# Up projection with weights unsplit and stationary on two column tiles, down projection unsplit on two column tiles

### What is the reference?

```python
D_MODEL, SEQ, D_FF, FFN_CONV = 1024, 512, 2816, 3     # batch 1, depth 1, everything float32

def reference(x, ...):
    h = x
    n = rms_norm(h, norm1_w[l])
    proj = n @ w_in[l]                                # 1024 -> 9248 columns
    ...                                               # chunked state space branch y_a, gated spatial branch y_b
    h = h + (g_a * p_a + g_b * p_b) @ w_out[l]
    n = rms_norm(h, norm2_w[l])
    up = causal_dwconv(n @ w_up[l], conv_f_w[l], conv_f_b[l])   # 1024 -> 5632, 3 taps over places
    a_up, v_up = jnp.split(up, 2, axis=-1)
    h = h + (jax.nn.silu(a_up) * v_up) @ w_down[l]    # 2816 -> 1024
    return rms_norm(h, final_norm_w)
```

### What does the change do?

The up projection no longer splits its weights. A raw 128 x 64 block of the unit is the stationary operand and the 66 rows move, in float32; two column tiles write channels 0 to 63 and 64 to 127 of a block to the two halves of the PSUM partitions. The result has channels on partitions, so the transposes of it are gone. The scale of each row, until now applied by ScalarE on the way out of PSUM, is broadcast over partitions by one matmul (`rows2`) and multiplied by VectorE. The down projection also takes the raw weights in float32, moving, with the unsplit product stationary: one 128-channel half of the unit's contraction goes to PSUM partitions 0 to 63, the other to 64 to 127. The two halves are added at the end as before. ScalarE and VectorE split units only up to 51. In the last unit the columns come as in all down units.

```diff
-        o1 = KF * 2 * OWN
-        both = t1h[:, 0:o1].rearrange("p (k r) -> p k r", k=KF)
-        mh, ml = kr(t1h, o1, KD), kr(t1l, o1, KD)
-        o2 = o1 + KD * ROWS
-        nh, nl = kr(t1h, o2, KD), kr(t1l, o2, KD)
+        fdn = flat_xs[:, 0:KF * OWN].rearrange("p (k r) -> p k r", k=KF)
+        mh, ml = kr(t1h, 0, KD), kr(t1l, 0, KD)
+        n2 = lambda k: (stage, cpre)[k // 4][:, k % 4, :]
...
-        ups = flat_xw[0:ROWS, 0:2 * W].rearrange("p (a n) -> p a n", a=2)
+        scaled = flat_xw[:, 0:2 * 4 * ROWS].rearrange("p (b f r) -> p b f r", b=2, f=4)
+        row_scale = flat_xw[:, 2 * 4 * ROWS:2 * 4 * ROWS + ROWS]
+        row_diag = flat_xw[0:ROWS, 2 * 4 * ROWS + ROWS:2 * 4 * ROWS + 2 * ROWS]
...
+        up_bank = lambda i: narrow[:, NARROW.index(f"up{i}") % 2, :]
...
             def product(i):
 
                 pool.wait_ge(f_silu, i + 1)
-                G.tensor_tensor(fs[:, i % 2, :, :], cv[:, i % 2, 0:2, :], cv[:, i % 2, 2:4, :],
+                G.tensor_tensor(fdn[:, 2 * i:2 * i + 2, :], cv[:, i % 2, 0:2, :], cv[:, i % 2, 2:4, :],
                                 ALU.mult).then_inc(f_prod, 1)
-                pool.wait_ge(f_prod, i + 1)
-                fhi = both[:, 2 * i:2 * i + 2, 0:OWN]
-                st.link(G.tensor_copy(fhi, fs[:, i % 2, :, :]))
-                G.tensor_tensor(both[:, 2 * i:2 * i + 2, OWN:2 * OWN], fs[:, i % 2, :, :], fhi.bitcast(F32),
-                                ALU.subtract).then_inc(f_lo, 1)
-
-            for i in range(2, FG):
-                if i == 2:
-                    product(0)
-                product(i - 1)
-            product(FG - 1)
+
+            for i in range(FG):
+                product(i)
             root(rsy[0:OWN, 4:5], msy[0:OWN, 4:5], OWN)
...
-                while nxt[0] <= min(last, NU - 1):
+                while nxt[0] <= min(last, U_UP - 1):
...
-            def split_h(c, buf):
-
-                wait_freed(act, f"h{c}")
-                A(nh[:, 4 * c:4 * c + 4, :], buf[:, :, :], ACT.Copy).then_inc(hn_hi, 1)
+            def square_h(c):
...
                 A(sink, hh[:, c * W:(c + 1) * W], ACT.Square, accum_out=ssq[0:ROWS, 8 + c:9 + c]).then_inc(h_sq, 1)
 
-            hi_to(ENDS["wo0"] + 4)
-            split_h(0, stage)
-            hi_to(ENDS["wo1"] + 4)
-            split_h(1, cpre)
-
-            def up_rows(i):
-
-                wait_end(act, f"up{i}")
-                if i >= 2:
-                    wait_bank(act, f"ut{i - 2}")
-                A(ups[:, i % 2, :], nbank(f"up{i}"), ACT.Copy,
-                  scale=rsy[0:ROWS, 5:6]).then_inc(free_narrow(f"up{i}"), 1)
+            square_h(0)
+            square_h(1)
+            wait_bank(act, "rows2")
+            A(row_scale, bank("rows2")[:, 0:ROWS], ACT.Copy).then_inc(rows_ready, 1)
 
             def silu_up(i):
                 act.wait_ge(f_conv, i + 1)
                 A(cv[:, i % 2, 0:2, :], cv[:, i % 2, 0:2, :], ACT.Silu).then_inc(f_silu, 1)
 
-            hi_to(ENDS["up0"] + 2)
-            act.wait_ge(r2_ready, 1)
             for i in range(FG):
-                e = ENDS[f"up{i}"]
-                hi_to(e + 2)
-                up_rows(i)
-                if i == 2:
-                    silu_up(0)
-                if i >= 2:
-                    hi_to(e + 3)
-                    silu_up(i - 1)
-            hi_to(U_DOWN + 5)
-            silu_up(FG - 1)
-            hi_to(NU - 1)
+                silu_up(i)
...
-                while nxt[0] <= min(last, NU - 1):
+                while nxt[0] <= min(last, U_UP - 1):
...
-            def turned_h(c, buf):
+            def turned_h(c):
                 wait_bank(dve, f"h{c}")
-                V.tensor_tensor(buf[:, :, :], by_row(bank(f"h{c}")), cols(C_N2 + 4 * c, ROWS),
+                V.tensor_tensor((stage, cpre)[c][:, :, :], by_row(bank(f"h{c}")), cols(C_N2 + 4 * c, ROWS),
                                 ALU.mult).then_inc(free_bank(f"h{c}"), 1)
 
-            def turned_h_low(c, buf):
-                dve.wait_ge(hn_hi, c + 1)
-                V.tensor_tensor(nl[:, 4 * c:4 * c + 4, :], buf[:, :, :], nh[:, 4 * c:4 * c + 4, :].bitcast(F32),
-                                ALU.subtract).then_inc(hn_lo, 1)
-
-            lo_to(ENDS["wo0"] + 2)
+            lo_to(U_UP - 1)
             residual(0)
-            turned_h(0, stage)
-            turned_h_low(0, stage)
+            turned_h(0)
             residual(1)
-            lo_to(ENDS["wo1"] + 2)
-            turned_h(1, cpre)
-            turned_h_low(1, cpre)
+            turned_h(1)
             dve.wait_ge(h_sq, 2)
             mean_square(msy[0:ROWS, 3:4], ssq[0:ROWS, 8:9], ssq[0:ROWS, 9:10], D)
-            lo_to(U_UP + 2)
             dve.wait_ge(rst_ready, 4)
-            V.tensor_tensor(rsy[0:ROWS, 5:6], rsy[0:ROWS, 3:4], valid[0:ROWS, NT:NT + 1], ALU.mult).then_inc(r2_ready, 1)
+            st.link(V.tensor_tensor(rsy[0:ROWS, 5:6], rsy[0:ROWS, 3:4], valid[0:ROWS, NT:NT + 1], ALU.mult))
+            V.tensor_scalar(row_diag, ident[0:ROWS, 0:ROWS], rsy[0:ROWS, 5:6], None, ALU.mult).then_inc(r2_ready, 1)
+            dve.wait_ge(rows_ready, 1)
 
             def conv_up(i):
 
-                wait_bank(dve, f"ut{i}")
                 if i >= 2:
                     dve.wait_ge(f_prod, i - 1)
                 halves = lambda ap: ap.rearrange("p (a f) n -> p a f n", a=2)
                 per_channel = lambda c: (par[:, c:c + 2 * KF].rearrange("p (a k) -> p a k", a=2)[:, :, 2 * i:2 * i + 2]
                                          .unsqueeze(3).to_broadcast([P, 2, 2, OWN]))
-                src, dst = halves(by_row(bank(f"ut{i}"))), halves(cv[:, i % 2, :, :])
+                wait_end(dve, f"up{i}")
+                rows = scaled[:, i % 2, :, :]
+                V.tensor_tensor(rows, by_row(up_bank(i)), row_scale.unsqueeze(1).to_broadcast([P, 4, ROWS]),
+                                ALU.mult).then_inc(free_narrow(f"up{i}"), 1)
+                wait_taken(dve, f"up{i}")
+                src, dst = halves(rows), halves(cv[:, i % 2, :, :])
                 near, far = halves(taps_up[:, 0, :, :]), halves(taps_up[:, 1, :, :])
                 tap = lambda n, to: V.tensor_tensor(to, src[:, :, :, n:n + OWN], per_channel(C_CFW + 44 * n), ALU.mult)
                 if i:
                     dve.wait_ge(f_conv, i)
                 own, one = st.mark(tap(2, dst)), st.mark(tap(1, near))
-                tap(0, far).then_inc(free_bank(f"ut{i}"), 1)
+                two = st.mark(tap(0, far))
                 st.wait(own)
                 own = st.mark(V.tensor_tensor(dst, dst, per_channel(C_CFB), ALU.add))
-                wait_freed(dve, f"ut{i}")
+                st.wait(two)
                 st.wait(one)
                 st.link(V.tensor_tensor(near, near, far, ALU.add))
                 st.wait(own)
                 V.tensor_tensor(dst, dst, near, ALU.add).then_inc(f_conv, 1)
 
-            for i in range(2, FG):
-                if i == 2:
-                    lo_to(ENDS["up1"] + 2)
-                    conv_up(0)
-                lo_to(ENDS[f"up{i}"] + 1)
-                conv_up(i - 1)
-            lo_to(U_DOWN + 3)
-            conv_up(FG - 1)
-            lo_to(NU - 1)
+            for i in range(FG):
+                conv_up(i)
             dve.wait_ge(fnw_in, 32)
             for c in range(2):
                 cut = slice(c * W, (c + 1) * W)
...
         for q in range(2):
             quad(U_UP + 2 * q + i if i < 2 else U_UP + 2 * i + q, w_up, 4 * q, cols)
     for d in range(KF // 2):
-        order = (1, 2, 0, 3) if U_DOWN + d == LAST else (1, 0, 2, 3)
-        units[U_DOWN + d] = w_down[2 * d * P:(2 * d + 2) * P].reshape(2, P, 2, W).transpose(order).reshape(P, 4, W)
+        units[U_DOWN + d] = w_down[2 * d * P:(2 * d + 2) * P].reshape(2, P, 2, W).transpose(1, 2, 0, 3).reshape(P, 4, W)
     return units.reshape(NU, P, 4 * W)
 
 

```

More of the change, by code:

```diff
@@ L70 @@
 QUARTERS = slice(0, W), slice(W, 2 * W)
-LAST = NU - 1
 HALVED = NU - 2
@@ L90 @@
     JOBS += [f"st{_j}", f"yd{_j}", f"off{_j}"] + ([f"yt{_j}"] if _j != 2 else [])
-JOBS += ["mix0", "mix1", "yb0", "yb1", "m0", "m1", "h0", "h1"] + [f"ut{i}" for i in range(FG)]
+JOBS += ["mix0", "mix1", "yb0", "yb1", "m0", "m1", "h0", "h1", "rows2"]
 J = {name: n for n, name in enumerate(JOBS)}
-def parts_split(u, half=0):
-    return u + 1 + half + max(0, u - HALVED)
 class Steps:
@@ L238, in build_program @@
         fnw = lambda c: mm_cols[0:ROWS, 0:W] if c else seg[0:ROWS, spare:spare + W]
-        ups = flat_xw[0:ROWS, 0:2 * W].rearrange("p (a n) -> p a n", a=2)
+        scaled = flat_xw[:, 0:2 * 4 * ROWS].rearrange("p (b f r) -> p b f r", b=2, f=4)
+        row_scale = flat_xw[:, 2 * 4 * ROWS:2 * 4 * ROWS + ROWS]
+        row_diag = flat_xw[0:ROWS, 2 * 4 * ROWS + ROWS:2 * 4 * ROWS + 2 * ROWS]
         cv = seg[:, 0:8 * OWN].rearrange("p (b f n) -> p b f n", b=2, f=4)
-        fs = seg[:, 8 * OWN:12 * OWN].rearrange("p (b f n) -> p b f n", b=2, f=2)
```

(71 more changed lines are left out.)

### Where does the old version spend its time?

How to read it: one execution, slowest core, us unless ns; L and a number is a source line. 1 busy time by engine, 2 the same in 40 slices (tenths; PEclk the granted TensorE clock), 3 DMA queues, 4 the chain that set the end, 5 groups by cost and what they waited for, 6 DMA issues and landing times.

```text
span 422.8 us, 4705 instructions; the slowest of 8 cores (418.1 to 422.8 us)
## 1 busy us (share of the span) xinstructions
PE 385.9 (91%) x1760; PEld 259.1 (61%) x1760; DVE 332.2 (79%) x363; ACT 250.9 (59%) x263; POOL 123.1 (29%) x107
## 2 busy tenths in 40 slices
PE   3979999989999999999998799999899898989792
PEld 3757688768778768857654455555555455554461
DVE  1688999974594485488369988398988999999994
ACT  2864369875472283083767568355776766757753
POOL 2210002932407005304213060400002456474730
PEclk9888999999999999999999999999999999999998
DMA  7999432522252061255469999899999989898801
GB/s 104 335 332 346 192 121 99 198 101 99 95 204 95 19 236 62 88 200 198 172 164 297 328 343 333 290 326 317 326 346 325 311 301 320 288 337 301 296 37 25
DMA packets 15575, 94.17 MB, mean 223 GB/s; under 512 B 2089, under 2 KB 2345, under 8 KB 5057
## 3 DMA queue, kind: packets, MB, share of 16 engines
q1 hardware_dynamic: 14733, 91.88, 64.3%
q10 hardware_dynamic: 820, 2.00, 1.9%
HBM read 93.61 MB, written 0.26 MB: 222 GB/s over the span
## 4 chain that ended last, share of the span: by engine, by line
PE 45%; DVE 38%; issue 9%; ACT 3%; DMA 3%; POOL 2%; SPq 1%; ACTq 0%; POOLq 0%; DVEq 0%
DVE wlo L772 19%; PE wide L1189 17%; PE narrow L1207 15%; DVE xs L855 4%; PE wide L1414 3%; DMA raw<-units 3%; PE aux L1347 2%; DVE seg L1116 2%; PE aux L1333 2%; ACT whi L491 1%; DVE xs L785 1%; DVE seg L1127 1%; DVE seg L1122 1%; DVE t1l L827 1%; DVE seg L1125 1%
## 5 line engine op out<-in xcount | busy, mean ns | idle before, releaser
L772 DVE TENSOR_TENSOR wlo<-raw,whi 128x2048 fp32r<-128x2048 f32 (+1 forms) x87 | 195.2, 2273 | 29.3 <-ACT whi L491 29.2
L491 ACT ACTIVATE whi<-raw 128x2048 fp32r<-128x2048 f32 (+1 forms) x85 | 157.7, 1876 | 16.7 <-PE narrow L1207 10.3
L1207 PE MATMUL narrow<-whi,t1h 128*66 128x512 f32 (+1 forms) x192 | 77.6, 404 | 11.1 <-DVE wlo L772 11.1
L1207 PE MATMUL narrow<-wlo,t1h 128*66 128x512 f32 (+1 forms) x192 | 75.5, 393 | 0.0
L1207 PE MATMUL narrow<-whi,t1l 128*66 128x512 f32 (+1 forms) x192 | 75.3, 392 | 0.0
L1189 PE MATMUL wide<-t1h,whi 128*128 128x512 f32 x160 | 67.2, 420 | 6.1 <-DVE t1l L799 3.8
L1189 PE MATMUL wide<-t1h,wlo 128*128 128x512 f32 x160 | 63.8, 399 | 0.0
L1189 PE MATMUL wide<-t1l,whi 128*128 128x512 f32 x160 | 63.8, 399 | 0.0
L1207 PEld LDWEIGHTS narrow<-whi,t1h 128*66 128x66 f32 (+1 forms) x192 | 26.2, 137 | 31.7 <-DVE wlo L772 10.9
L855 DVE SCALAR_TENSOR_TENSOR xs<-wide,par,xs 128x511 f32<-128x511 f32 (+2 forms) x48 | 31.9, 738 | 10.7 <-ACT xs L500 10.7
L1189 PEld LDWEIGHTS wide<-t1h,whi 128*128 128x128 f32 x160 | 31.0, 194 | 13.9 <-issue 5.1
(11 more groups left out here) (245 smaller groups left out, 556.8 us busy)
## 6 DMA issues: line engine op xcount, KB each, us to landing
raw<-units SPq DMA_DIRECT2D x82, 1024.0 KB, 7.2
raw<-units SPq DMA_DIRECT2D x5, 512.0 KB, 8.5
btok<-x_cols SPq DMA_DIRECT2D x4, 256.0 KB, 8.0
seg<-x_cols SPq DMA_DIRECT2D x4, 256.0 KB, 7.8
btok<-ln ACTq DMA_DIRECT2D x2, 512.0 KB, 11.2
raw<-units SPq DMA_DIRECT2D x2, 256.0 KB, 6.7
xs<-spatial ACTq DMA_DIRECT2D x1, 264.0 KB, 6.7
out<-va SPq DMA_DIRECT2D x1, 256.0 KB, 3.0
```

Of the source, the lines that this page charges most:

```text
L491: A(high(u)[:, part], loaded_unit(u)[:, part], ACT.Copy).then_inc(hi_ready, 1)
L772: V.tensor_tensor(unit(u)[:, part], loaded_unit(u)[:, part], high(u)[:, part].bitcast(F32), ALU.subtract).then_inc(lo_ready, 1)
L1207: ins = MM(o, a(kk), weights(u, kk, 0, W, w), start=first and biased is None and kk == 0 and i == 0, stop=last and kk == 3 and i == 2)
```

### What were the times without the change?

| | |
|---|---|
| median of 3 runs | 425.08 us (424.55 to 425.43) |
| the profiled execution's own time | 424.55 us |
| its span, slowest core (all cores 418.1 to 422.8) | 422.8 us |
| busy over the span: TensorE, its weight loads, VectorE, ScalarE, GpSimd | 385.9, 259.1, 332.2, 250.9, 123.1 us |
| HBM read | 93.61 MB, 222 GB/s over the span |
| stretch 300 to 310 us: TensorE, VectorE, ScalarE busy; DMA share; GB/s | 9.13, 9.96, 6.45 us; 1.00; 329 |
| stretch 350 to 360 us: the same | 9.10, 9.96, 5.39 us; 0.92; 315 |
| stretch 390 to 400 us: the same | 7.48, 9.97, 7.59 us; 0.86; 288 |
| stretch 400 to 410 us: the same | 9.85, 10.00, 7.39 us; 0.27; 105 |
| split on VectorE (L772), 128 x 2048, after 280 us | 40 times, mean 2364 ns |
| convolution on VectorE, one group (L1116 x3, L1122, L1125, L1127) | 3 x 409, 414, 436, 425 ns |
| first normalised rows for the up projection (L1089) | ready at 312.4 us |

### What was predicted before the run?

With VectorE off the path, weight transfers were taken as the bound, if TensorE keeps up: 398 us, plus 1.3 us of last passes, 7.7 us of tail and 2.3 us from span to median, about 409 us; range 402 to 427 us.

### Faster or slower?

New time over old: 0.9729, so faster.

| | before | after |
|---|---|---|
| median | 424.81 us (4 runs, 424.52 to 425.43) | 413.25 us (4 runs, 411.79 to 415.16) |
| ratio, 95% interval | | 0.9729 [0.9687, 0.9770] |
| span of the slowest core | 422.8 us (core 3) | 411.5 us (core 1) |
| first to last matmul of the down projection, median of the 8 cores (start of the last record) | 385.3 to 413.1 us | 378.3 to 399.1 us |

The account below looks back on a forecast made before the run.

Parts of the forecast that it names:

- VectorE leaves the path, and the transfers set the bound: Up phase: VectorE keeps about 3 us per two units against 6.2 us of transfer; weights end at 398 us.
- the sum: Kernel end: 398 + 1.3 + 7.7 = 407 us of span, plus 2.3 us to the median, about 409 us.
- TensorE's passes are fast enough because the two column tiles overlap: Both projections: overlapped, an up unit takes about 1.9 us, a down unit 1.8 us; without any overlap, about 445 us.
- The last matmul comes 1.3 us after the last transfer: End of the down projection: with nothing to split, the last half unit needs four passes, some 1.3 us.
- The tail of 7.7 us from the last matmul to the end of the span: Kernel end: from the last matmul to the end of the span stay 7.7 us.
- The distance from the span to the median: Added after the span of 407 us to reach the median time: 2.3 us.

Follow-up runs that it names:

- the first variant: The changed kernel with the down projection of before, its weights and product split again, down splits behind the last three up steps: 421.4 us, ratio 0.9923.

### Why the prediction held, and which step of it missed

The main cause of the gain is that no unit of weights passes through VectorE any more, in either projection. Before, VectorE was busy 9.9 of 10 us with one split of 2.3 us per unit and the convolution between them. By the medians of the 8 cores the last transfer now lands at 396.3 instead of 402.2 us, and the last matmul ends 3.4 instead of 10.9 us after it. The down projection starts 7.0 us earlier (378.3 instead of 385.3 us) and lasts 20.8 instead of 27.8 us. Both halves are needed: the change of the up projection alone took 421.4 us (ratio 0.992), that of the down projection alone 419.7 us (0.987), both 413.3 us (0.973). I had first put the gain down to the up projection; with it alone the down phase still lasted 27.5 us. Having VectorE do the last convolution two splits earlier changed nothing there (ratio 0.993). In that variant VectorE was busy 8.8 to 10.0 of 10 us between 390 and 400 us, and on the four cores whose clock stayed at 2.4 GHz through the down phase the phase still took 26.2 us: there the eleven splits of 2.3 us, some 25 us of VectorE's time, set its length. On the slowest core of the first variant the clock had a part as well, with TensorE busy 10.0 of 10 us at a granted clock of 0.71.

*VectorE leaves the path, and the transfers set the bound.* Right. VectorE fell to 2.3 to 5.3 us of 10 in the up phase, with the transfers at share 0.92 to 1.01. The prediction had them end at 398 us; on the slowest core they ended at 399.7 us, with 32.75 MB where 32.5 were reckoned. One reading behind this step was off, without weight in the sum: the last transfer before was put at 402 us, 13 us ahead of the last matmul. That is the median of the cores (402.2 us); on the slowest, whose matmuls end at 415.1 us, it landed at 404.7 us, 10.4 us ahead.

*TensorE's passes are fast enough because the two column tiles overlap.* Right; the prediction called this likely, with no row before to show it. 128 passes with 64 weight columns and 66 moving take 3.95 us, 31 ns each, where one after another 60 ns were reckoned; 54 ns were measured when nearly all passes used one tile only. A down unit takes 1.9 us (1.8 predicted). With one tile of 128 columns a pass took 112 ns and the kernel was at 0.996 of before, against 0.973 with two. The Trainium skill, "TensorEngine Tiling (Array Packing)", Key Properties, says that different tiles can do weight loads and matmuls in parallel; both phases agree (31 instead of 54 ns a pass in the up projection, 0.24 us in the down projection where one tile of 128 columns took 0.43 to 0.45 us).

*The last matmul comes 1.3 us after the last transfer.* This step failed: it came 4.1 us after it (403.8 against 399.7 us on the slowest core), which is most of the distance between 409 and 413 us. The sum treated TensorE as having spare time, 3.9 us of work in 6.2 us of transfer for each pair of units. The spare time was taken by waits for its own instructions: 21.9 us in ten pauses of up to 3.0 us, after every 128 passes, that is 256 instructions. Each of the ten ended 1.3 to 1.6 us after a 16 KB packet of the instruction queue had landed. So the up phase ended at 383 us with down units already waiting in their buffers, and 11 of them at 1.9 us make 20.8 us. Three runs bear this out. In a kernel that leaves out most passes of the second column tile, with 72 instead of 128 passes a group, the same transfers and the same 3.9 us of work, the waits fell to 5.8 us, the last matmul came 1.5 us after the last transfer, and the kernel took 409.8 us, the figure of the sum. With half of the bytes the pauses stayed at multiples of 128 passes (11.9 us in all), so it was not the weights. With passes of 112 ns there were none. The waits cost far less at the end than their 22 us, since for most of that time the transfers would have held TensorE anyway: between the changed kernel and the one with 72 passes lie 3.5 us of the kernel's time and about 2 us of the median core's last matmul. What the clock cost in the up phase is contained in this difference.

The Trainium skill, "Runtime: NRT & Kernel Launch", Instruction fetch mechanics, says that instructions are refilled in 16 KiB blocks of 256, which the trace shows (10 packets with 0.16 MB between 318 and 380 us, 2 in the kernel before). It also says that the fetch is hidden by the rate of issue; here it was not, and the measurement decides.

*The tail of 7.7 us from the last matmul to the end of the span* stayed 7.7 us. The distance from the span to the median was 1.8 us instead of 2.3.

The clock may have a smaller part in the miss. On the slowest core, after the stretches 340 to 350 and 360 to 370 us, in which TensorE was busy 5.2 and 5.5 of 10 us, its granted clock fell from 2.4 to 1.2 GHz for a while: 0.83 on the mean between 350 and 360 us, where one block of 127 passes took 5.55 us instead of 3.95, and 0.72 between 370 and 380 us. After 320 to 330 us, with 5.9 us busy, it stayed at 1.00. No run isolated what the clock cost.

Left open: why the two halves together bring more than their sum (ratio 0.973 against 0.992 and 0.987). By the medians of the 8 cores the last matmul starts 5.3 us earlier with the up projection alone, 6.2 us with the down projection alone and 14.0 us with both. Most of the missing 2.5 us is the start of the down phase, which is at 378.3 us with both and at 380.3 us with the up projection alone; no run shows why.

### What carries over to other kernels?

When an engine that split or copied operands leaves the path, bound the new time by the transfers that remain, and then ask what TensorE must do after the last of them. Cutting matmuls into short ones on two column tiles makes more instructions: 256 instructions that run in 4 us outran their own supply under a full stream of weights, and often under half of it, while those that last 14 us did not. Two changes that relieve the same engine in two phases should each be run alone, since the phase that is left can eat up most of what the other gave.

### What was not expected of the hardware?

- Under transfers of 330 to 340 GB/s, TensorE began a new block of 256 instructions every 5.6 to 7.0 us (3.9 us of passes and a wait of up to 3.0 us); with half of the traffic every 4.7 to 5.9 us, some blocks without a wait.
- Every such wait ended 1.3 to 1.6 us after a 16 KB packet of the instruction queue had landed.
- Two column tiles take float32 passes with 64 weight columns and 66 moving in 31 ns each, so a block of 128 columns in 62 ns; as one pass with 128 weight columns it takes 112 ns.
- These waits bear no name in the profile: they stand as "issue", and only their even spacing, their place in the middle of a unit and the packets of the instruction queue tell what they are.
